# Expert weights converted to bf16 in DRAM, and a fixed block for each expert's first rows

## The diff under test

In the mixer and the first ten chunks of cross-attention, GpSimd issues 96 DMAs, DRAM to DRAM, each of which reads 2 MB of one expert's weights in float32 and writes 1 MB of bf16. The blocks become 63: one for each expert's first 128 rows, whose weights SyncE loads from a known place, and 31 for the rows beyond, whose weights are gathered from the bf16 copy by an index computed in the kernel. The two kinds are interleaved in a fixed sequence. Four weight buffers and four row buffers take the place of two, three output buffers that of two; the first three blocks' weights are loaded ahead of the scatter. TensorE transposes the rows of block n+2 and does the up-projection of block n+1 ahead of the down-projection of block n. The row buffer is zeroed during the mixer by seven DMAs instead of 64 in cross-attention. In the last stage, gathers run up to four chunks ahead, the norm uses Ln and Exp in place of Sqrt and a reciprocal, and lags one chunk.

```diff
+    wec = [nc.dram_tensor("wec%d" % m, [NE * 128, 4096], BF16, kind="Internal").ap() for m in range(3)]
...
+            wring = sbn(pbc, "wring", 3, [128, 3, 4096], BF16)
...
+            def wtile(n, m):
+                return wring[n % 4][:, m, :] if n % 4 < 3 else xn3B[:, 4 * m:4 * m + 4, :].rearrange("p a b -> p (a b)")
...
+            seq = ([((e + 0.5) / NE, e) for e in range(NE)]
+                   + [(0.14 + 0.85 * ((j % 16) + (0.5, 0.9)[j // 16]) / 16, NE + j) for j in range(NOV)])
+            seq = [blk for place, blk in sorted(seq)]
...
+            rows_T(0)
+            rows_T(1)
+            up(0)
+            for n in range(NBLK):
+                if n + 2 < NBLK:
+                    rows_T(n + 2)
+                if n + 1 < NBLK:
+                    up(n + 1)
+                down(n)
...
+            def convert(count):
+                for n in range(converted[0], min(converted[0] + count, 3 * NE)):
+                    rows = slice(n // 3 * 128, (n // 3 + 1) * 128)
+                    pool.dma_start(out=wec[n % 3][rows, :], in_=we_d[n % 3][rows, :]).then_inc(conv_in, 16)
+                    converted[0] += 1
...
                     scale_x(s + 2, i)
+                    if i % 4 == 1 or (i % 4 == 3 and s >= 9):
+                        convert(1)
...
                     if s > PS and 7 <= i < 15:
                         store(s - 1, i - 7)
+                    if i % 4 == 3:
+                        convert(1)
                 for kc in range(8):
                     if s > PS:
                         scale_x(s + 1, kc)
+                    if kc % 4 == 3:
+                        convert(1)
                 for j in range(8):
                     gain(s, j)
+                    if j % 4 == 3:
+                        convert(1)
                 for j in range(8):
                     gate(s, j, 0)
+                    if j % 4 == 3:
+                        convert(1)
                 for j in range(8):
                     gate(s, j, 1)
+                    if j % 2:
+                        convert(1)
...
+            for n in range(NBLK):
+                if seq[n] >= NE:
+                    j = seq[n] - NE
+                    pool.wait_ge(dn_ps, 2 * (n - 3))
+                    for m in range(3):
                         pool.indirect_dma_start(
+                            out=wtile(n, m), out_offset=None, in_=wec[m][:, :],
+                            in_offset=bass.IndirectOffsetOnAxis(ap=idxWi[:, j:j + 1], axis=0), bounds_check=last_row,
+                            oob_is_err=False).then_inc(gath_in[n % 4], 16)
...
+                if s < 7:
+                    sp.dma_start(out=xbuf[9 * s * 128:9 * (s + 1) * 128, :].rearrange("(n p) d -> p n d", p=128),
+                                 in_=qT[:, 0:2, :].rearrange("p a b -> p (a b)").unsqueeze(1).to_broadcast([128, 9, D])
+                                 ).then_inc(xz_st, 16)
...
-            for blk in range(NBLK):
-                sp.dma_start(out=xbuf[blk * 128:(blk + 1) * 128, :], in_=zrow[:]).then_inc(xz_st, 16)
...
+            def load_weights(n):
+                if n < NBLK and seq[n] < NE:
+                    if n >= 4:
+                        sp.wait_ge(dn_ps, 2 * (n - 3))
+                    for m in range(3):
+                        sp.dma_start(out=wtile(n, m), in_=wec[m][seq[n] * 128:(seq[n] + 1) * 128, :]).then_inc(we_in[n % 4], 16)
...
+            sp.wait_ge(conv_in, 16 * 3 * NE)
+            for n in range(3):
+                load_weights(n)
             sp.wait_ge(scat, 16 * 2 * NCH)
             barrier(sp, 2)
```

More of the change, by code:

```diff
@@ L22 @@
 NE = 32
-NBLK = 64
+NOV = 31
+NBLK = NE + NOV
 EPS = 1e-6
@@ L243, in build @@
                 ones32 = sb(pd, "ones32", [128, NE])
-                ebf = sb(pd, "ebf", [128, NBLK])
-                inv = sb(pd, "inv", [128, NBLK])
-                idxWf = sb(pd, "idxWf", [128, NBLK, 2])
+                ebf = sb(pd, "ebf", [128, NOV])
+                inv = sb(pd, "inv", [128, NOV])
+                start0 = sb(pd, "start0", [128, NE])
+                delta = sb(pd, "delta", [128, NE])
+                isov = sb(pd, "isov", [128, NCH, NE])
                 incl = sb(pd, "incl", [128, NCH, NE])
@@ L260, in build, with xrow, rgt, yot @@
                 slt = sbn(pc, "silu", 2, [128, 512])
[L261 to L264, removed]
+                ob = sbn(pc, "ob", 3, [128, D])
+                stc = sbn(pc, "stc", 3, [128, 4])
+            def wtile(n, m):
+                return wring[n % 4][:, m, :] if n % 4 < 3 else xn3B[:, 4 * m:4 * m + 4, :].rearrange("p a b -> p (a b)")
+            def xrow(n):
+                return xn3B[:, 12 + n % 4, :]
+            def rgt(k, c):
+                return wring[k][:, c % 4 // 2, :].bitcast(F32)[:, c % 2 * D:(c % 2 + 1) * D]
+            def yot(c):
+                return wring[2][:, c % 3, :].bitcast(F32)[:, 0:D]
+            seq = ([((e + 0.5) / NE, e) for e in range(NE)]
+                   + [(0.14 + 0.85 * ((j % 16) + (0.5, 0.9)[j // 16]) / 16, NE + j) for j in range(NOV)])
+            seq = [blk for place, blk in sorted(seq)]
+            def gathers(n, i):
+                return sum(1 for b in range(i, n, 4) if seq[b] >= NE)
+            def weights_in(n):
+                g = gathers(n + 1, n % 4)
+                return (we_in[n % 4], 48 * (n // 4 + 1 - g)) if seq[n] < NE else (gath_in[n % 4], 48 * g)
         phase_done, h_mul, xTb_rdy, ein_v, PT_rdy, gif_ps, dg_rdy = (
@@ L308, in build @@
         x1_in = sems("x1_in", 2)
-        ob_st = sems("ob_st", 2)
-        rg_in = sems("rg_in", 4)
-        y_st = sems("y_st", 2)
+        ob_st = sems("ob_st", 3)
+        gath_in = sems("gath_in", 4)
+        y_st = sems("y_st", 3)
         xTf_in = sems("xTf_in", 2)
@@ L345, in build @@
         tr2_bank = banks[6][:].bitcast(BF16)
+        xbT_bank = [banks[6][:].bitcast(BF16), banks[7][:].bitcast(BF16)]
         bank_of, tr_of, stream = {}, {}, []
         N_CONST = 7
-        N_SETUP = 8
+        N_SETUP = 9
         def emptied(kind, s, j):
@@ L789, in tensor_program, with rows_T @@
             barrier(pe, 2)
[L792 to L795, removed]
+            def rows_T(n):
+                pe.wait_ge(xb_in[n % 4], 16 * (n // 4 + 1))
+                if n >= 2:
+                    pe.wait_ge(xbT_rdy, n - 1)
                 for k in range(8):
-                    ins = pe.transpose(out=tr2_bank[:, k * 128:(k + 1) * 128], in_=xb[p][:, k * 128:(k + 1) * 128],
+                    ins = pe.transpose(out=xbT_bank[n % 2][:, k * 128:(k + 1) * 128], in_=xrow(n)[:, k * 128:(k + 1) * 128],
@@ L798, in tensor_program, with up @@
                                        identity=identb[:])
                 ins.then_inc(xbT_ps, 1)
[L800 to L805, removed]
+            def up(n):
+                pe.wait_ge(xbT_rdy, n + 1)
+                done, count = weights_in(n)
+                pe.wait_ge(done, count)
+                if n >= 2:
+                    pe.wait_ge(hg_rdy, n - 1)
+                for m in range(2):
+                    w = wtile(n, m).rearrange("p (k f) -> p k f", k=8)
@@ L806, in tensor_program @@
                     for fc in range(4):
                         for kc in range(8):
-                            ins = pe.matmul(bk[:, fc * 128:(fc + 1) * 128], lhsT=w[:, kc, fc * 128:(fc + 1) * 128],
-                                            rhs=xbT[p][:, kc, :], start=kc == 0, stop=kc == 7)
+                            ins = pe.matmul(banks[2 * (n % 2) + m][:, fc * 128:(fc + 1) * 128],
+                                            lhsT=w[:, kc, fc * 128:(fc + 1) * 128], rhs=xbT[n % 2][:, kc, :],
+                                            start=kc == 0, stop=kc == 7)
@@ L810, in tensor_program, with down @@
                     ins.then_inc(up_ps, 1)
-                pe.wait_ge(hg_rdy, bi + 1)
+            def down(n):
+                w = wtile(n, 2).rearrange("p (k f) -> p k f", k=4)
+                pe.wait_ge(hg_rdy, n + 1)
                 for half in range(2):
-                    if bi:
-                        pe.wait_ge((ob_a, ob_v)[half], bi)
+                    if n:
+                        pe.wait_ge((ob_a, ob_v)[half], n)
                     for fc in range(4):
-                        ins = pe.matmul(banks[4 + half][:], lhsT=hgT[p][:, fc, :],
-                                        rhs=w2b[p][:, fc, half * 512:(half + 1) * 512], start=fc == 0, stop=fc == 3)
+                        ins = pe.matmul(banks[4 + half][:], lhsT=hgT[n % 2][:, fc, :], rhs=w[:, fc, half * 512:(half + 1) * 512],
+                                        start=fc == 0, stop=fc == 3)
@@ L1042, in scalar_program @@
             act.wait_ge(main_in, 48)
+            act.wait_ge(xz_st, 16 * 7)
             for s in range(PS, NS):
@@ L1089, in scalar_program @@
             barrier(act, 0)
-            act.wait_ge(setup, N_SETUP + 5)
+            act.wait_ge(setup, N_SETUP + 4)
             for mc in range(2):
```

(146 more changed lines are left out.)

77 lines of the change are left out of this document (26 added, 51 removed).

## The computation

```python
dest_sorted = (pstarts[e_sorted] + jnp.arange(A) - starts[e_sorted])   # rows sorted by expert, padded to 128
...
def block_ffn(args):            # one block: 128 rows of a single expert
    tok, e = args
    xb = xt[tok]
    hb = jax.nn.silu(xb @ w1[e]) * (xb @ w3[e])     # 1024 -> 512
    return hb @ w2[e]                               # 512 -> 1024
...
y_assign = out_buf[dest].reshape(N, MOE_TOPK, D)
y = jnp.einsum('nk,nkd->nd', gate, y_assign)
```

## The kernel as it stood

| | us |
|---|---|
| median of 3 runs | 3714.98 (3703.69 to 3772.15) |
| profiled execution | 3704.24, its span 3703.2 on core 2 |
| first wait for the cross-attention key weights (a 42.69 us one) begins | 1586.28 |
| loads of the block indices end the cross-attention stage | 2276.84 |
| first expert weight load is issued | 2349.34 |
| last store of an expert block | 3593.66 |
| TensorE, VectorE, ScalarE, GpSimd busy | 1979.0, 1213.5, 1156.6, 905.1 |

### Profiler output for the unedited kernel

How to read it: one execution, slowest core, us unless ns; L and a number is a source line. 1 busy time by engine, 2 the same in 40 slices (tenths; PEclk the granted TensorE clock), 3 DMA queues, 4 the chain that set the end, 5 groups by cost and what they waited for, 6 DMA issues and landing times.

```text
span 3703.2 us, 46068 instructions; the slowest of 8 cores (3584.0 to 3703.2 us)
## 1 busy us (share of the span) xinstructions
PE 1979.0 (53%) x13944; PEld 1214.9 (33%) x13944; DVE 1213.5 (33%) x2669; ACT 1156.6 (31%) x2060; POOL 905.1 (24%) x1071
## 2 busy tenths in 40 slices
PE   2478888877677768614555542134333433435540
PEld 1244444433333333312343331133323333334430
DVE  1355666757265564501333334000000000000116
ACT  1356666654344434302433331001100110111112
POOL 3233333221412222100000001422232232233433
PEclk9788988999898989856777775566776777777875
DMA  8865663432524333294000000899999999994226
GB/s 193 155 125 128 133 130 100 154 117 80 143 91 97 120 92 114 64 216 126 18 12 18 18 1 20 180 187 183 184 186 183 182 186 184 182 194 116 61 80 238
DMA packets 170352, 462.26 MB, mean 125 GB/s; under 512 B 32000, under 2 KB 54784, under 8 KB 160384
## 3 DMA queue, kind: packets, MB, share of 16 engines
q0 software_dynamic: 95152, 216.10, 35.2%
q1 hardware_dynamic: 65744, 209.64, 18.0%
q10 hardware_dynamic: 9216, 33.56, 2.9%
HBM read 666.83 MB, written 102.76 MB: 208 GB/s over the span
## 4 chain that ended last, share of the span: by engine, by line
PE 29%; DMA 25%; DVE 15%; issue 12%; POOL 6%; ACT 6%; another core or an unknown queue 5%; DVEq 1%; ACTq 0%; SPq 0%; POOLq 0%
DMA s_w2b<-w2r,s_idxWi 17%; PE bank L479 7%; PE bank L459 5%; DVE s_cacc L1382 4%; PE bank L808 4%; DMA s_Wkv<-w_xkv 3%; PE bank L743 3%; PE bank L816 2%; DMA s_xTs<-xT_seq 2%; DMA x1s<-s_x1o 2%; PE bank L693 2%; POOL s_w3b L1918 1%; POOL s_w1b L1918 1%; POOL s_xTb L1815 1%
## 5 line engine op out<-in xcount | busy, mean ns | idle before, releaser
L808 PE MATMUL bank<-s_xbT,s_w1b 128*128 128x128 bf16 x2048 | 207.8, 293 | 594.8 <-DMA s_w2b<-w2r,s_idxWi 570.3
L808 PEld LDWEIGHTS bank<-s_xbT,s_w1b 128*128 128x128 bf16 x2048 | 194.6, 137 | 604.8 <-issue 604.8
L1760 DVE TENSOR_TENSOR s_hgT<-bank,s_silu 128x512 bf16<-128x512 f32 x64 | 44.3, 692 | 1036.3 <-PE bank L808 909.4
L479 PE MATMUL bank<-s_wsb,s_xTb 128*128 128x512 bf16 x1536 | 362.2, 389 | 25.3 <-DMA s_wsb<-wst 15.2
L1382 DVE SCALAR_TENSOR_TENSOR s_cacc<-s_pre,s_convw,s_cacc 128x512 f32<-128x512 f32 x480 | 360.2, 750 | 36.6 <-ACT s_cacc L892 2.2
L1918 POOL DMA_INDIRECT s_w1b<-w1r,s_idxWi x128 | 127.5, 996 | 756.8 <-PE bank L816 732.9
L1219 ACT ACTIVATE s_silu<-bank 128x512 f32<-128x512 f32 x64 | 38.2, 597 | 741.2 <-PE bank L808 695.6
L1815 POOL TENSOR_SCALAR s_xTb<-s_xTs,s_gmix 128x512 bf16<-128x512 f32 x128 | 200.0, 1564 | 136.4 <-DMA s_xTs<-xT_seq 135.7
L459 PE MATMUL bank<-s_xTb,s_Wk 128*128 128x512 bf16 x768 | 211.8, 426 | 0.0
L479 PEld LDWEIGHTS bank<-s_wsb,s_xTb 128*128 128x128 bf16 x1536 | 147.2, 100 | 196.6 <-issue 45.2
L479 PE MATMUL bank<-s_Wv,s_xTb 128*128 128x512 bf16 x768 | 190.9, 393 | 33.1 <-ACT s_vw L914 33.1
(11 more groups left out here) (259 smaller groups left out, 3476.1 us busy)
## 6 DMA issues: line engine op xcount, KB each, us to landing
s_wsb<-wst SPq DMA_DIRECT2D x74, 1024.0 KB, 5.0
s_xt<-xseq ACTq DMA_DIRECT2D x64, 512.0 KB, 4.5
s_xTs<-xT_seq SPq DMA_DIRECT2D x128, 256.0 KB, 3.6
obuf<-s_ob SPq DMA_DIRECT2D x64, 512.0 KB
wst<-w_in POOLq DMA_DIRECT2D x16, 1024.0 KB, 12.3
xbuf<-s_zrow SPq DMA_DIRECT2D x64, 256.0 KB, 13.4
s_xb<-xbuf SPq DMA_DIRECT2D x64, 256.0 KB
x1s<-s_x1o POOLq DMA_DIRECT2D x32, 256.0 KB, 4.7
```

Source lines behind the costliest of these rows:

```text
L479: ins = pe.matmul(bk[:], lhsT=xin(s)[:, kc, c * 128:(c + 1) * 128], rhs=w[:, kc, off:off + 512], start=kc == 0, stop=kc == 7)
L808: ins = pe.matmul(bk[:, fc * 128:(fc + 1) * 128], lhsT=w[:, kc, fc * 128:(fc + 1) * 128], rhs=xbT[p][:, kc, :], start=kc == 0, stop=kc == 7)
```

## Forecast, written ahead of the run

The prediction took the expert blocks, where the change acts most, as bound by bringing in weights. Its sum was 3715 - 620 (experts) - 35 (last stage) - 40 (zeroing) + 80 (conversions) = 3100 us, range 2960 to 3240.

## Measured

The kernel now needs 5.1% less time.

The kernel takes 3525.25 us (median of 4 runs, 3515.92 to 3530.28) where the kernel before takes 3717.01 us: a ratio of 0.9493, 95% interval 0.9457 to 0.9528. 3100 us was predicted. The profiled execution took 3525.22 us, its slowest core 3524.2 us. In some executions, whatever the kernel, the cores of one die show a lower clock and the time is some per cent longer: medians and ranges here are over all runs, ratios leave those runs out.

A forecast was written before the change was run, and what follows sets the result against it.

The forecast's parts named there:

- the price of a conversion: Mixer and cross-attention: each of 96 conversions takes 6 us of all DMA engines, at 175 GB/s.
- the 516 that were counted: Mixer: 86 conversions at 6 us each take 516 us of all DMA engines.
- The 80 us: Charge for the 96 conversions, 86 of them in the mixer, added to the forecast time.
- The 0.49 busy: Mixer, later part: DMA engines 0.49 busy before the change, cited beside the 516 us of conversions.
- residual stores wait behind conversions: GpSimd's queue: stores of 4.7 us behind conversions of 12.3 us each hold up ScalarE, then TensorE; 80 us charged.
- 620 us were to be saved: Expert stage: 1244 us before, 620 after, so about 620 us saved, including a filled pipeline at the start.
- The price of a block: Expert stage: a bf16 block moves 3.9 MB, which takes 12.4 us of DMA at 314 GB/s.
- 630 were counted: Expert stage: about 47 blocks at 12.4 us and 16 empty ones at about 3 us make 630 us of DMA.
- the 620 us forecast: Expert stage's length after the change, 620 us, from 630 us by DMA and 540 us by TensorE, interleaved.
- The small terms: Cross-attention saves 40 us without the zeroing at its start; the last stage saves 35 us with gathers four chunks ahead.
- The strongest way to slower: No conversion hidden, stores and input loads queue behind: 1181 us in place of 80, 4200 us; chance of slower 0.02.

## Afterwards

### Why the prediction was wrong

**The direction was right, and in the experts for the reason given.** The prediction took the expert stage of the kernel before as bound by bringing in float32 weights. That stage kept the DMA engines 0.88 busy for 1244 us, which is 1095 us of their time; with bf16 weights it is 0.66 of 769 us, or 508 us. The 1095 us would not have fitted into the 769. How much the deeper buffers and TensorE's new order gave beside that, no run separates. The kernel became 5.1% faster.

**The main cause of the missing gain is that converting the weights loaded the DMA engines of the mixer (0.47 to 0.82 busy) so far that its own loads came late.** The prediction charged 80 us; the mixer became 344 us longer (1586 to 1930 us on the slowest cores). With all conversions moved out of it, and nothing else, it ended at 1579 us in the median of the cores, against 1886 us with them on the same chip; before the change it was 1582 us, on another chip. The failed step is the price of a conversion: 6 us of all DMA engines, from the 175 GB/s that the expert loads had moved. Measured, a conversion took 8.9 us in the mixer, 768 us in all in place of the 516 that were counted, and 9.9 us in cross-attention, where it kept the engines 0.97 busy. The 175 GB/s count bytes written, and the expert loads wrote to the chip's own memory; a conversion also writes to DRAM. Plain copies in DRAM that wrote as many bytes took 4.7 us each and delayed the mixer by 100 us in place of 307, so the bytes written don't set the price by themselves.

An explanation that fits, but that no run shows by itself, goes by the bytes that pass through DRAM. An expert block of the kernel before was 6.29 MB of weights, 0.26 of rows and 0.52 of results in 22.1 us, or 320 GB/s; a conversion reads 2.10 MB and writes 1.05 MB, and at 320 GB/s that is 9.8 us, close to the 9.9 measured. At lower load both kinds took about three quarters of this price: conversions 7.6 us with half of them in the mixer, copies 4.7 us where it gives 6.6.

The 80 us were set against the conversions without a working. With the zeroing but without conversions the mixer kept the DMA engines busy for 0.51 x 1598 = 815 us; 86 x 9.9 = 851 us more makes 1666 us, more than the 1598 us that it lasted. And the delay begins well before the sum is full: with half of the conversions, at 0.68 busy, it was some 60 us, with all of them, at 0.82 busy, more than 300. The 0.49 busy that the prediction named as the stage's later part comes from a stretch that runs 84 us into cross-attention: the mixer's four output steps were 0.35 busy, the twelve steps ahead of them 0.64.

The Trainium skill (DMA: Bandwidth & Descriptors, Where 436 GB/s comes from) gives about 358 GB/s as the share of one core in the bandwidth of its HBM. The 320 GB/s measured here lie 11% below that; whether the memory or the DMA engines set them, no run here separates.

**The way the delay came about was not the one that was priced.** The prediction had residual stores wait behind conversions in GpSimd's queue. These stores landed in 5.9 us instead of 4.7, and ScalarE's wait for them grew from 101.5 to 132.4 us. It named input loads behind conversions too, in its path to slower, but these are not in GpSimd's queue. What grew were loads in other queues: in SyncE's the inputs took 10.5 us instead of 3.6 and the streamed weights 14.8 instead of 5.0, in ScalarE's another load of the inputs 10.5 instead of 4.5. SyncE's input loads have two buffers, so GpSimd, which scales them, waited 478.5 us for them instead of 135.7, and TensorE waited for GpSimd 285.9 us instead of 158.4. Without conversions GpSimd waited 159.8 us and the loads landed in 4.2 and 4.9 us; with half of the conversions it waited 263.9 us.

The Trainium skill (DMA: Bandwidth & Descriptors, Queues, rings and completion order) says that a DMA engine goes round-robin between the queues that have work for it. Loads in two queues that take two to three times as long when another queue is full fit this, but the turns themselves no run here shows.

**The expert stage was costed as bound by bandwidth, and it was held up by the order in one queue.** 620 us were to be saved there, 475 were. The price of a block, 12.4 us of DMA, was too high: the stage took 508 us of DMA time, 555 with the stretch ahead of it in which the first weights are loaded, where 630 were counted. But it lasted 769 us, with the DMA engines only 0.66 busy. SyncE issued the 256 KB of rows behind 3 MB of weights of the same block, though TensorE needs the rows after one further block and the weights after two, and TensorE waited for the rows. With the two calls swapped, and nothing else, the stage took 635 us at 0.83 busy, and the kernel 0.9153 of the time before, against 0.9493. The prediction took the DMAs of a block as a sum and had no term for the order in which they are issued. That the swapped stage lasts about the 620 us forecast is in part luck: neither bound filled it (527 us of DMA time, 408 us of TensorE), and TensorE still waited 207 us for rows.

**The small terms held roughly**: 33 us for cross-attention without the zeroing (40 predicted; putting it back there cost some 30) and 21 us in the last stage (35), which no run took apart. Indices and scatter, forecast at nothing, took 6 us more.

**The two failures account for the miss.** 264 us in the mixer and 145 in the experts are 409 of the 425 us between 3100 and 3525. With both mended, half of the conversions moved to cross-attention and the calls swapped, the kernel took 3156 us on a chip where the kernel before took 3697. The strongest way to slower, no conversion hidden at all, did not come: 344 us became visible of the 768 that they took of the DMA engines.

### What to carry to other kernels

Before moving transfers under another stage, price them by transfers of the same kind, with the same ends, in a saturated stage, and not by the bytes that another kind writes: here the same cast cost 6 us per MB written into the chip's own memory and up to 9.9 us into DRAM. Compare the sum with the DMA time that each part of the stage has left; here delay began before the engines were full (some 60 us at 0.68 busy), in a stage whose input loads had two buffers. Spread background work over all stages with idle DMA engines: half of it in each of two stages cost some 60 us in the one and 14 in the other, all of it in either more than 300. Within a queue, issue what is needed soonest first: the swap of two calls gave 134 us.

### What the runs showed of the hardware

- A cast from DRAM to DRAM that writes 1 MB took 9.9 us of all DMA engines where one followed the other (0.97 busy), 8.9 us in a stage 0.82 busy and 7.6 us in one 0.68 busy; the same cast into the chip's own memory moved 175 GB/s, 6 us per MB. A copy from DRAM to DRAM that writes 1 MB took 4.7 us in a stage 0.72 busy.
- With 86 such casts in GpSimd's queue, loads of 256 KB and 1 MB in SyncE's queue landed in 10.5 and 14.8 us instead of 3.6 and 5.0.
- Zeroing 16.5 MB in the mixer cost about 50 us beside the conversions and nothing measurable without them (the mixer ended at 1579 us with the zeroing in it, at 1582 us without).
- A 256 KB load took 15.87 us behind loads of 1 MB in its queue. Issued ahead of the three that it had followed, the median of 63 such loads fell from 11.8 to 6.3 us; the longest still took 19.3 us.
